# Two decoder layers with three token mixers: projections cut into parts between score pieces, a root moved to GpSimd, and a setup that works as x arrives

## The chip, the cores and the metric

The kernel runs on the 8 cores of one Trainium2 chip. Each core computes one of the 8 sequences of the batch, all of it, and the cores exchange nothing. The metric is the device time in microseconds (us) of the slowest core. A core has five engines that follow their own instruction streams and meet only at semaphores: TensorE (PE, matmuls into PSUM), VectorE (DVE), ScalarE (ACT), GpSimd (POOL) and SyncE (SP, which here only issues DMAs). Sixteen DMA engines per core carry all transfers and the DMA transposes.

## The reference, cut to what matters

```python
for l in range(2):
    h = rms_norm(x, norm_pre[l])                      # x: (2048, 1024) per core
    u = h @ w_in[l]                                   # 1024 -> 7328 columns, then split
    # mixer a: 4 heads, two score maps each, 128-wide v, T5 bias, all earlier keys
    s = einsum('bqhmd,bkhmd->bhmqk', q, k) * scale + bias
    w = softmax(s)[:, :, 0] - lam * softmax(s)[:, :, 1]
    oa = rms_norm(w @ v, da_subln[l]) * (1 - lam_init)
    # mixer b: 8 heads over latents of rank 256 and 128, rotary part, all earlier keys
    # mixer c: 8 heads in a window of 128 keys, with sinks and bias
    y = (sigmoid(g0) * ((oa * silu(a_z)) @ w_br_a[l]) + sigmoid(g1) * ((ob * silu(b_z)) @ w_br_b[l])
         + sigmoid(g2) * ((oc * silu(c_z)) @ w_br_c[l]))
    x = x + rms_norm(y @ w_out[l], norm_post[l])
    x = x + sigmoid(x @ w_ple_gate[l]) * (p[l] @ w_ple_proj[l])
```

## The kernel before, in words

A setup makes the rotary tables, the bias tables and the first normalised x, transposed, in `hT`. Then come, for each of the two layers, an attention stage, a merge stage (gates and the three output products) and an output stage; all engines meet at each stage's end (`stage_end`). The change touches the setup and the attention stage.

*The attention stage* is a list of 224 jobs (`JOBS`): mixer a has 4 heads of 16 jobs, one per tile of 128 queries, mixer b 8 heads of 16, mixer c 8 of 4. The query tiles of a head alternate between long and short (8, 0, 9, 1, ... 15, 7). A job of mixer a or b has score pieces of up to 1024 keys (`pieces`): four for a long tile of mixer a (two chunks, two maps), two for a short one; two and one in mixer b. The pieces use two pairs of PSUM banks in turn. For a piece TensorE multiplies (`scores`, L699) and adds the bias near the diagonal by a matmul with the identity (L703, L706). VectorE copies the piece to SBUF and keeps the row minimum of the negated scores (L1007), ScalarE takes the exponential (L850 for a, L856 for b), VectorE in mixer a joins the two maps (`merge`, L1020 to L1026), SyncE issues the DMA transpose of the probabilities, and 4 jobs later in a, 6 in b and c (`LAG`, `DUE`), TensorE multiplies them with v (`product`, L725, L733).

*Projections.* The columns of `u` that a head needs are made while the head before runs. A unit is one PSUM bank of a projection: `aq`, `ak` (8 matmuls of 512 columns), `av` (8 of 512), `az`, `bz`, `cz` (gates: two tiles of 8 matmuls of 256), `lat` (latents, 8 of 416), `kv`, `cv` (32 of 128), and the small `bq`, `bk`, `bv`. `UNITS` says which units belong to which head, `spread` deals them out over the head's pieces in proportion to keys seen, and `project` issues one unit as a whole behind a piece, into banks 6 and 7 in turn. ScalarE evacuates a unit (`finish`); GpSimd finishes gates (L1314 to L1329: products and sum), latents and rotary queries, and issues the weight loads for later units. On every engine the order is written out by hand, job by job, and followed strictly.

*The row scale of mixer a.* ScalarE copies the outputs of four tiles and sums their squares (`o_copy`). For each half of a head (eight tiles) VectorE then computes the reciprocal root by a Newton iteration on eight columns (`a_scale`, L1038 to L972), eight times in a layer, and GpSimd multiplies outputs, root and gate (`a_u`, L1401, L1409). SyncE transposes the head's result after that.

*The setup.* SyncE loads constants and 16 tiles of x; GpSimd meanwhile issues the first five weight loads. ScalarE squares the tiles (L900). VectorE computes all 16 roots at once (L1150 and on), then normalises tile by tile into two buffers (L1156) that SyncE transposes into `hT` (L1609). The bias tables need a row of 383 values per head that is stored to DRAM (L1604) and loaded back as a Toeplitz matrix (L1606); TensorE reverses it and VectorE makes twelve tables (L1164 to L1175), after the normalisation. Mixer c's tables are stored at the end (L1611).

## Time and profile before

| what | us |
|---|---|
| median of 3 runs | 2783.76 (2779.03 to 2784.77) |
| profiled execution | 2800.11 |
| its span on the slowest core (core 2) | 2798.5 |
| the other cores' spans | 2754.4 to 2795.4 |
| setup, first layer's attention, merge, output stage (core 2, about) | 118, 912, 260, 187 |
| PE, DVE, ACT, POOL busy in the span | 79%, 56%, 48%, 37% |

In the tables by stretch each engine's busy time is in us, with the number of its instructions behind it; PEclk is the share of TensorE's full clock that was granted; the DMA share is the mean busy share of the 16 DMA engines. PEld are the weight loads of TensorE.

### The profile page before, as it was taken

To read this page: it belongs to the slowest core of one execution; us is meant where nothing else is said; L and a number is where in the kernel's file an instruction comes from. 1 tells how busy PE (TensorE), PEld (TensorE's weight loads), DVE (VectorE), ACT (ScalarE), POOL (GpSimd) and SP (SyncE) were. 2 spreads that over 40 slices of the span, in tenths; PEclk is the share of its full clock that TensorE was granted. 3 is DMA by queue.
4 is the path that set the end of the run, shared out by engine and by line. 5 is a ranking of instruction groups with operands and counts; after the bars stand their busy time and mean duration, and the time that the engine had idled before them with its cause. 6 is when DMAs were issued, how large, how long until landed. Compare 5 with 4: busy or idle time off the path is not lost.

```text
span 2798.5 us, 47789 instructions; the slowest of 8 cores (2754.4 to 2798.5 us)
## 1 busy us (share of the span) xinstructions
PE 2216.8 (79%) x13908; PEld 1099.4 (39%) x14026; DVE 1566.6 (56%) x3302; ACT 1355.4 (48%) x2974; POOL 1039.5 (37%) x1574
## 2 busy tenths in 40 slices
PE   0388878867778979998987887878676798899998
PEld 0134434344446334443332434334353553344443
DVE  1447777877774552223562678677777556322255
ACT  2045556557775642222342555646677666222233
POOL 0005333364445014553561515234452530355343
PEclk9989889578898989998778887876788899899999
DMA  9523324439997974662853243342999788565345
GB/s 201 91 31 54 69 52 69 85 63 154 174 157 122 164 119 36 79 72 72 179 153 49 38 71 61 63 71 61 144 158 172 128 124 150 76 68 69 48 143 151
DMA packets 827576, 282.68 MB, mean 101 GB/s; under 512 B 782220, under 2 KB 811320, under 8 KB 826936
## 3 DMA queue, kind: packets, MB, share of 16 engines
q1 hardware_dynamic: 686648, 230.44, 41.3%
q0 software_dynamic: 140672, 49.16, 17.1%
q8 instruction: 119, 1.95, 0.3%
q14 instruction: 137, 1.12, 0.1%
HBM read 137.81 MB, written 25.18 MB: 58 GB/s over the span
## 4 chain that ended last, share of the span: by engine, by line
PE 52%; DVE 12%; issue 11%; DMA 9%; SPq 8%; POOL 4%; ACT 3%; DVEq 1%; POOLq 0%; ACTq 0%
PE ps L535 12%; DMA arena<-arena 7%; PE ps L542 6%; PE ps L609 5%; SPq L1496 5%; PE ps L699 5%; PE ps L622 4%; PE ps L581 4%; PE ps L554 4%; DVE arena L1007 3%; DVE arena L1026 3%; PE ps L703 2%; PE ps L615 2%; PE ps L678 2%; ACT arena L840 1%
## 5 line engine op out<-in xcount | busy, mean ns | idle before, releaser
L699 PE MATMUL ps<-arena 96*128 96x512 bf16 (+7 forms) x1280 | 431.5, 406 | 225.0 <-DVE arena L1007 214.5
L1007 DVE TENSOR_SCALAR_CACHE_REDUCE arena<-ps 128x1024 f32<-128x1024 f32 (+7 forms) x512 | 495.8, 989 | 200.5 <-PE ps L703 91.4
L850 ACT ACTIVATE arena<-arena 128x1152 f32<-128x1152 f32 (+15 forms) x256 | 306.1, 1201 | 150.7 <-DVE arena L1007 149.9
L535 PE MATMUL ps<-arena 128*128 128x512 bf16 x1504 | 362.9, 381 | 17.0 <-SPq L507 15.4
L856 ACT ACTIVATE arena<-arena 128x1152 bf16<-128x1152 f32 (+15 forms) x256 | 306.3, 1198 | 130.6 <-DMA arena<-arena 77.2
L1187 DVE SCALAR_TENSOR_TENSOR arena<-arena,ps 128x512 f32<-128x512 f32 x192 | 132.1, 688 | 384.2 <-ACT arena L910 382.0
L1007 DVE TENSOR_SCALAR_CACHE_REDUCE arena<-ps,arena 128x128 f32<-128x128 f32 (+7 forms) x256 | 208.6, 817 | 211.9 <-PE ps L706 115.8
L910 ACT ACTIVATE arena<-ps 128x512 f32<-128x512 f32 x192 | 114.6, 597 | 415.3 <-PE ps L542 415.3
L1314 POOL TENSOR_TENSOR arena<-arena 128x512 f32<-128x512 f32 x96 | 129.6, 1350 | 377.4 <-ACT arena L797 377.3
L609 PE MATMUL ps<-arena 128*128 128x512 bf16 x792 | 217.4, 423 | 62.9 <-SPq L507 24.8
L699 PEld LDWEIGHTS ps<-arena 64*128 64x128 bf16 (+1 forms) x1280 | 97.8, 101 | 388.0 <-issue 373.5
L622 PE MATMUL ps<-arena 128*128 128x256 bf16 x1536 | 207.7, 295 | 33.7 <-DMA arena<-w_in 22.7
L535 PEld LDWEIGHTS ps<-arena 128*128 128x128 bf16 x1536 | 150.8, 98 | 197.6 <-issue 18.4
L1026 DVE SCALAR_TENSOR_TENSOR arena<-arena 128x1152 bf16<-128x1152 f32 (+15 forms) x128 | 200.8, 1569 | 22.6 <-DVE arena L1022 21.7
L542 PE MATMUL ps<-arena 128*128 128x512 bf16 x752 | 195.7, 380 | 0.8
L622 PEld LDWEIGHTS ps<-arena 128*128 128x128 bf16 x1536 | 158.3, 106 | 70.8 <-issue 42.0
L1229 POOL DMA_DIRECT2D arena<-w_in x52 | 47.1, 911 | 321.4 <-PE ps L609 182.8
L733 PE MATMUL ps<-arena 128*128 128x64 bf16 x2176 | 118.3, 203 | 44.6 <-DMA arena<-arena 44.2
L1445 POOL TENSOR_TENSOR arena<-arena 128x512 f32<-128x512 f32 x64 | 81.7, 1276 | 191.3 <-DVE arena L1187 191.3
L840 ACT ACTIVATE arena<-ps,arena 128x256 bf16<-128x256 f32 x256 | 117.7, 471 | 68.3 <-DVE arena L986 61.7
L609 PEld LDWEIGHTS ps<-arena 128*128 128x128 bf16 x832 | 84.0, 107 | 165.4 <-issue 102.3
L733 PEld LDWEIGHTS ps<-arena 128*128 128x128 bf16 x2176 | 102.1, 105 | 103.7 <-issue 85.6
(177 smaller groups left out, 3739.4 us busy)
## 6 DMA issues: line engine op xcount, KB each, us to landing
arena<-w_in POOLq DMA_DIRECT2D x68, 256.0 KB, 6.8
arena<-x SPq DMA_DIRECT2D x32, 512.0 KB, 13.0
arena<-arena SPq DMA_TRANSPOSE x588, 3.6
x_scr<-arena SPq DMA_DIRECT2D x16, 512.0 KB, 3.2
arena<-x_scr SPq DMA_DIRECT2D x16, 512.0 KB, 4.3
out<-arena SPq DMA_DIRECT2D x16, 512.0 KB, 3.2
u_scr<-arena SPq DMA_DIRECT2D x14, 512.0 KB, 3.7
arena<-u_scr SPq DMA_DIRECT2D x14, 512.0 KB, 6.3
```

What stands on the lines that cost most here:

```text
L535: pe.matmul(PS(pg), WG[wb][:, kc, br, :], hT[:, kc, tb * 512:(tb + 1) * 512], start=kc == 0, stop=kc == 7)
L542: mm = pe.matmul(PS(pg + 1), WB[wb][:, kc, br, :], uT[:, UPLACE[br * 4 + kc], tb * 512:(tb + 1) * 512], start=kc == 0, stop=kc == 3)
L609: mm = pe.matmul(PS(b), w[:, kc, :], hT[:, kc, tb * 512:(tb + 1) * 512], start=kc == 0, stop=kc == 7)
L622: mm = pe.matmul(PS(b)[:, t2 * 256:(t2 + 1) * 256], hT[:, kc, t * 128:(t + 1) * 128], Wz[:, kc, :], start=kc == 0, stop=kc == 7)
L699: mm = pe.matmul(ps[:, 0:b - a], q, kr[hd % 2][p0:p0 + K, a:b], start=True, stop=True)
L733: mm = pe.matmul(PS(bank)[:, (n % 4) * 64:(n % 4 + 1) * 64], pt[:, j, :], vB[hd // 2][:, j, (hd % 2) * 64:(hd % 2 + 1) * 64], start=j == 0 ...
L840: ins = act.activation(out=dst[:, i4, :], in_=src[:, i4, :], func=AF.Exp, scale=-1.0, bias=mn4[:, n % 2, i4:i4 + 1], accum_out=dB[:, d_col ...
L850: ins = act.activation(out=buf[:, 0:N], in_=buf[:, 0:N], func=AF.Exp, scale=-1.0, bias=mn[:, 4 * (n % 4) + 2 * m + (last // 2):4 * (n % 4) ...
L856: act.activation(out=PB[slot4(n)][:, 0:N], in_=SB[s_slots(n)[0]][:, 0:N], func=AF.Exp, scale=-1.0, bias=mn[:, 4 * (n % 4) + last:4 * (n % ...
L1007: dve.tensor_scalar(out=buf[:, c0:c0 + w], in0=PSP((pair + 2 * p) % 4)[:, 0:w], scalar1=0.0, scalar2=start, op0=ALU.add, op1=ALU.min, accu ...
L1026: dve.scalar_tensor_tensor(out=PB[slot4(n)][:, 0:N], in0=b[:, 0:N], scalar=c, in1=a[:, 0:N], op0=ALU.mult, op1=ALU.add).then_inc(s_W.h, s_ ...
L1496: sp.dma_start_transpose(out=PT[pt_no(n)][:, 0:nb, :], in_=PB[slot4(n)][:, 0:nb * 128]).then_inc(s_PT[n % 4].h, s_PT[n % 4].mark(l, n, by=16))
```

## The change

It does five things.

1. `project` takes a part of a unit: `NPART` parts per kind (halves of the accumulation for `aq`, `ak`, `av`, `lat`; tiles for gates, `kv`, `cv`). `spread` deals out parts by `WEIGHT` instead of whole units by count.
2. Five `lat` units move from mixer a's head 2 to head 1, and the eight `bz` units of the first half from a's head 3 to b's head 0, where they are all dealt out over the first half of the head's keys.
3. `product` of mixer a is cut into thirds, one behind each of the pieces 1, 2 and 3 of a four-piece job; in all other jobs it stands behind the last piece, where it stood behind the first.
4. The row scale of mixer a (`a_scale`) goes from VectorE to GpSimd, into `a_u`, as single tensor operations (`pool_rsqrt`).
5. Setup: the norm roots are computed on GpSimd in four groups of four tiles as the squares come; VectorE makes four bias tables before each of the first three groups' normalisations; the normalised tiles have four buffers; the store and load of the Toeplitz rows go from SyncE's queue, behind x, to ScalarE's, ahead of its squares; the first five weight loads are issued by GpSimd after its second group.

```diff
-    ("a", 1): four("aq", 2) + four("ak", 2) + eight("az", 1),
-    ("a", 2): [("lat", t) for t in range(16)] + four("aq", 3) + four("ak", 3) + four("kv"),
-    ("a", 3): four("bq", 0) + four("bk", 0) + four("bv", 0) + eight("bz", 0),
-    ("b", 0): four("bq", 1) + four("bk", 1),
+    ("a", 1): four("aq", 2) + four("ak", 2) + eight("az", 1) + [("lat", t) for t in range(5)],
+    ("a", 2): [("lat", t) for t in range(5, 16)] + four("aq", 3) + four("ak", 3) + four("kv"),
+    ("a", 3): four("bq", 0) + four("bk", 0) + four("bv", 0),
+    ("b", 0): eight("bz", 0) + four("bq", 1) + four("bk", 1),
...
+NPART = dict(aq=2, ak=2, ck=2, cq=2, av=2, lat=2, az=2, bz=2, cz=2, kv=4, cv=4, bq=1, bk=1, bv=1)
+WEIGHT = dict(aq=10, ak=10, ck=10, cq=10, av=10, lat=9, az=11, bz=11, cz=11, kv=7, cv=7, bq=8, bk=3, bv=4)
...
+        total = sum(w for _, _, w in slots) * {("a", 0): 0.9, ("b", 7): 0.9, ("b", 0): 0.5}.get(hk, 1.0)
+        load = sum(WEIGHT[u[0]] for u, _ in parts)
...
-            due = min(len(units), int(math.ceil(len(units) * run / total)))
+            due = done
+            while due < len(parts) and spent + WEIGHT[parts[due][0][0]] / 2 <= load * run / total:
+                spent += WEIGHT[parts[due][0][0]]
+                due += 1
...
-        def project(u):
+        def project(u, part):
...
+            last = part == np_ - 1
+            kcs = range(8 * part // np_, 8 * (part + 1) // np_)
-            if pos >= 2:
+            if pos >= 2 and part == 0:
                 pe.wait_ge(s_ev.h, s_ev.at(l, ALLU[pos - 2]))
...
-                for j in range(i + 1):
+                for j in range((i + 1) * part // parts, (i + 1) * (part + 1) // parts):
...
-                if p == 0:
-                    for j in DUE.get(n, []):
-                        product(j)
+                for j in DUE.get(n, []):
+                    if JOBS[j][0] == "a" and np_ == 4:
+                        if p > 0:
+                            product(j, p - 1, 3)
+                    elif p == np_ - 1:
+                        product(j, 0, 1)
...
+        act.wait_ge(s_setv.h, s_setv.at("tv"))
+        act.dma_start(out=scr_d.ap(), in_=tvec[0:12, :]).then_inc(s_scr.h, s_scr.mark("t", by=16))
+        act.wait_ge(s_scr.h, s_scr.at("t"))
+        act.dma_start(out=Thk, in_=AP(scr_d, 0, [[1, 128], [383, 12], [1, 256]])).then_inc(s_scr.h, s_scr.mark("thk", by=16))
...
+        for g in range(4):
+            for hd in range(4 * g, min(4 * g + 4, 12)):
+                tables(hd)
...
+            dve.wait_ge(s_r0.h, s_r0.at(g))
+            for t in range(4 * g, 4 * g + 4):
+                if t >= 4:
+                    dve.wait_ge(s_h0[t % 4].h, s_h0[t % 4].at(t - 4))
+                dve.scalar_tensor_tensor(out=hn0[t % 4], in0=xall[t], scalar=stat[:, 16 + t:17 + t], in1=gpre0,
+                                         op0=ALU.mult, op1=ALU.mult).then_inc(s_hn.h, s_hn.mark(0, t))
...
+    def pool_rsqrt(pool, y, n, done, *key):
+        v = pv[:, 0:n]; c = pc[:, 0:n]
+        def step(ins):
+            ins.then_inc(s_ps.h, s_ps.mark())
+            pool.wait_ge(s_ps.h, s_ps.n)
+        step(pool.tensor_scalar(out=y.bitcast(I32), in0=v.bitcast(I32), scalar1=-0.5, scalar2=float(0x5f3759df), op0=ALU.mult, op1=ALU.add))
+        step(pool.tensor_scalar(out=v, in0=v, scalar1=-0.5, scalar2=None, op0=ALU.mult))
+        for it in range(3):
+            step(pool.tensor_tensor(out=c, in0=y, in1=y, op=ALU.mult))
+            step(pool.tensor_tensor(out=c, in0=c, in1=v, op=ALU.mult))
+            step(pool.tensor_scalar(out=c, in0=c, scalar1=1.5, scalar2=None, op0=ALU.add))
+            ins = pool.tensor_tensor(out=y, in0=c, in1=y, op=ALU.mult)
+            if it < 2:
+                step(ins)
+        ins.then_inc(done.h, done.mark(*key))
...
-            pool.wait_ge(s_ra.h, s_ra.at(l, hd, half))
+            pool.wait_ge(s_O.h, s_O.at(l, n // 4))
...
+            pool_rsqrt(pool, rsA[:, 8 * half:8 * half + 8], 8, s_ra, l, hd, half)
+            pool.wait_ge(s_ra.h, s_ra.n)
...
-        first_loads(pool, 0)
+        for g in range(4):
+            pool.wait_ge(s_sq.h, s_sq.at("x", 4 * g + 3))
+            pool.wait_ge(s_r0.h, s_r0.n)
+            pool.tensor_scalar(out=pv[:, 0:4], in0=stat[:, 4 * g:4 * g + 4], scalar1=1.0 / D_, scalar2=EPS, op0=ALU.mult, op1=ALU.add
+                               ).then_inc(s_ps.h, s_ps.mark())
+            pool.wait_ge(s_ps.h, s_ps.n)
+            pool_rsqrt(pool, stat[:, 16 + 4 * g:20 + 4 * g], 4, s_r0, g)
+            if g == 1:
+                first_loads(pool, 0)
```

## Rows read from the trace of the kernel before

**Rows 1.** Stretches (a's heads 0-3, b's 0, 1-6): PE, PEld, DVE, ACT, POOL, PEclk, DMA.
```profile
150.00:271.00 121.00, 102.84 (x576) 48.95 (x582) 75.26 (x154) 66.45 (x147) 40.93 (x31) 0.90 0.27 42
271.00:380.00 109.00, 82.66 (x499) 40.07 (x501) 86.03 (x171) 59.05 (x131) 45.40 (x36) 0.85 0.32 56
380.00:492.00 112.00, 90.07 (x593) 43.94 (x596) 81.43 (x185) 68.92 (x214) 34.18 (x34) 0.91 0.41 69
492.00:601.00 109.00, 82.98 (x476) 42.17 (x476) 85.10 (x171) 59.67 (x128) 44.71 (x56) 0.64 0.34 66
601.00:642.00 41.00, 25.41 (x183) 14.56 (x183) 29.64 (x76) 22.32 (x45) 18.14 (x36) 0.67 0.80 140
642.00:857.00 215.00, 160.43 (x1686) 103.23 (x1686) 152.94 (x407) 162.53 (x285) 93.52 (x199) 0.87 0.96 162
```

**Rows 2.** Groups by line, VectorE: busy and mean, then idle before, by releaser.
```profile
L1007 DVE TENSOR_SCALAR_CACHE_REDUCE arena<-ps 128x1024 f32<-128x1024 f32 (+7 forms) x512 | 495.8, 989 | 200.5 <-PE ps L703 91.4 <-PE ps L699 55.6 <-PE ps L706 32.6
L1007 DVE TENSOR_SCALAR_CACHE_REDUCE arena<-ps,arena 128x128 f32<-128x128 f32 (+7 forms) x256 | 208.6, 817 | 211.9 <-PE ps L706 115.8 <-PE ps L703 86.7 <-DVE arena L1007 0.8
```

**Rows 3.** Order of time (start, us): one row scale in a quiet stretch.
```profile
301.97 0.16 DVE L1038 SCALAR_TENSOR_TENSOR arena<-arena 128x8 f32<-128x8 f32 x1
...
305.65 1.22 DVE L1007 TENSOR_SCALAR_CACHE_REDUCE arena<-ps 128x1024 f32<-128x1024 f32 x1 [0.26 <-DVE arena L972]
```

**Rows 4.** The same, beside GpSimd's gate units: VectorE, GpSimd, TensorE.
```profile
353.58 1.22 DVE L1038 SCALAR_TENSOR_TENSOR arena<-arena 128x8 f32<-128x8 f32 x1
...
354.74 1.26 POOL L1314 TENSOR_TENSOR arena<-arena 128x512 f32<-128x512 f32 x1
...
365.54 1.01 PE L699 MATMUL ps<-arena 64*128 64x512 bf16 x2 [11.64 <-DVE arena L1007]
```

**Rows 5.** Order of time in the setup.
```profile
21.18 0.54 DVE L1147 COPY arena<-ps 12x383 f32<-12x383 f32 x1
...
32.41 1.86 SPq L1604 DMA_DIRECT2D scr<-arena  x1
...
52.34 0.39 SPq L1606 DMA_DIRECT2D arena<-scr  x1
52.64 1.06 ACT L900 ACTIVATE arena<-arena 128x1024 bf16<-128x1024 f32 x1 [1.87 <-DMA arena<-x]
...
57.61 0.17 DVE L1150 TENSOR_SCALAR arena<-arena 128x16 f32<-128x16 f32 x1 [35.89 <-ACT arena L900]
...
63.55 2.05 PE L519 MATMUL ps<-arena 128*128 128x256 f32 x4 [46.84 <-DMA arena<-scr]
...
94.16 2.48 DVE L1156 SCALAR_TENSOR_TENSOR arena<-arena 128x1024 bf16<-128x1024 f32 x2 [2.15 <-DMA arena<-arena]
```

**Rows 6.** The chain that ended last, at the setup's end.
```profile
113.67 3.85 DMA bc_scr<-arena
```

**Rows 7.** Order of time on GpSimd in layer 0's output stage: small operations, weight loads.
```profile
1340.02 0.19 POOL L955 TENSOR_SCALAR arena<-arena 128x2 int32<-128x2 int32 x1 [0.22 <-POOL arena L1472]
...
1345.23 4.48 POOL L1229 DMA_DIRECT2D arena<-w_in  x5 [0.56 <-POOL arena L968]
...
1358.01 1.07 POOL L1472 TENSOR_SCALAR arena<-arena 128x1 f32<-128x1 f32 x1
```

**Rows 8.** Order of time on GpSimd: gate units, then the products of a row scale.
```profile
562.29 1.27 POOL L1314 TENSOR_TENSOR arena<-arena 128x512 f32<-128x512 f32 x1 [25.91 <-ACT arena L797]
...
565.00 1.28 POOL L1314 TENSOR_TENSOR arena<-arena 128x512 f32<-128x512 f32 x1
...
621.48 2.04 POOL L1401 TENSOR_TENSOR arena<-arena 128x512 f32<-128x512 f32 x2
...
625.96 0.32 POOL L1360 TENSOR_TENSOR arena<-arena 128x64 f32<-128x64 f32 x1
```

**Rows 9.** Order of time on TensorE: one gate unit at either clock level.
```profile
203.88 3.62 PE L622 MATMUL ps<-arena 128*128 128x256 bf16 x16
...
351.98 1.92 PE L622 MATMUL ps<-arena 128*128 128x256 bf16 x16
```

More of the change, by code:

```diff
@@ L745, in product @@
                 o_free[bank] = (s_Od, (l, st, hd, s))
-            mm.then_inc(s_V.h, s_V.mark(l, n))
+            if part == parts - 1:
+                mm.then_inc(s_V.h, s_V.mark(l, n))
         for u in FIRST:
-            project(u)
+            for part in range(NPART[u[0]]):
+                project(u, part)
         for n in range(NSLOT):
@@ L866, in o_copy @@
             if s in (3, 11) and hd > 0:
-                act.wait_ge(s_nw.h, s_nw.at("rows", l, hd - 1, half))
                 act.wait_ge(s_ua.h, s_ua.at(l, hd - 1, half))
@@ L1090, in dve_attention @@
                 merge(n - 1)
-            for j in DUE.get(n - 2, []):
-                if JOBS[j][0] == "a" and j % 8 == 7:
-                    a_scale(j)
             for j in DUE.get(n - 1, []):
```

132 lines of the change are left out of this document (61 added, 71 removed).

## The prediction

> **What bounds the kernel now.** I read the busy times of the stretches first, then the groups of instructions with what ended their idle time, then the order of time where a wait was long. A layer's attention (some 900 us of the span, twice) has no single bound [rows 1]. In head 0 of the first mixer TensorE is busy 103 of 121 us and VectorE waits; in heads 1 and 3 VectorE is busy 86 of 109 and 85 of 109 us, TensorE 83 of each; in head 2 both have slack and ScalarE is busy 69 of 112. In heads 1 to 6 of the second mixer the 16 DMA engines are busy 96% of the time with transposes of probabilities, so nothing that this change does to the compute engines is worth much there.
>
> Two things stall the first mixer. VectorE's pieces (L1007) wait for the end of the bias matmuls (L703), 91.4 + 86.7 = 178 us in the whole run, 89 a layer [rows 2]: TensorE runs a whole projection and a whole product between two score pieces. And eight times a layer VectorE stops to work out the row scale of eight tiles: thirteen dependent operations on 8 columns. In a quiet stretch they hold it from 301.97 to 305.65, 3.7 us [rows 3]. Beside gate units that GpSimd finishes in operations of 1.26 us, the same instruction takes 1.22 us in place of 0.16, and TensorE stood 11.64 us for want of a free PSUM pair [rows 4]. In layer 0 six of the eight take 3.6 to 4.1 us, one 10.5 and one 7.5: 40 us.
>
> The setup before the first layer is one line: all of x squared, one root for 16 tiles at 57.61, normalisation from about 61 to 96.6, two tiles in 2.48 us after a wait of 2.15 us for a transpose, then the twelve bias tables, then a store of 3.85 us that ends at 117.5 [rows 5, 6].
>
> **The change, part by part.**
>
> *Setup.* The tables need the Toeplitz load. Its source is stored at 32.41, behind x on SyncE's queue, and is down only at 52.34; the load then takes until the first table matmul at 63.55, 11 us [rows 5]. Now ScalarE issues both as soon as VectorE has copied the row, 21.18 + 0.54 = 21.7 us. The trace has no store from that queue beside x: between 3.85 us (the last store, alone [rows 6]) and 20 us (32.41 to 52.34). I take 5, as it no longer stands behind the x loads of its own queue, so 27. The load took 11 us alone; beside x I take 15, with ends 11 and 22: 42. From then on VectorE has the tables, 113.7 - 96.6 = 17 us, and 16 normalisations at 1.24 us, 20 us, interleaved: 79. What it waits for is earlier: the squares take 1.24 us each (four from 52.64 to 57.61 [rows 5]), and 16 from 27 end at 47, if x is there, which it should be, since the five weight loads no longer run beside it. GpSimd's root is 15 steps; in a later stage 14 such operations take 4.65 us there (1340.02 to 1345.23 less 0.56 idle [rows 7]), 0.33 each, and as all of the new ones wait for the one before I take 0.36: 5.4 us a group. With the five weight loads in between (4.48 us to issue [rows 7]) the last group is ready at 47 + 5.4 + 4.5 = 57, while VectorE comes to it at about 74. With four buffers in place of two the 2.15 us waits for transposes go. After the last tile come its transpose, its issue and the store, 5.5 us: 84.5 instead of 117.9. The weight loads, moved from 1.6 us to about 45, now share the DMA engines with the transposes; I take 1.5 us off for that. Saved: 32. Ends: 39 (store 3.85, load 11) and 12 (20 and 22). ScalarE's wait for the store holds back only the squares, which have 17 us to spare before VectorE wants the last root.
>
> *Row scale on GpSimd.* VectorE loses 40 us a layer. Not all is time: where TensorE was the later one (head 0) the stall was cover. I count 70%, 28 us a layer, because TensorE idled in most of it (11.64 us around the 10.5 us one [rows 4]). Ends: 14 and 40. On GpSimd it becomes 18 steps of 0.36 us, 7 us with the waits ahead; slow steps there took 1.07 us [rows 7], which would make 19. GpSimd is busy 34 to 45 of 109 to 121 us in heads 0 to 3 [rows 1], so two more of 7 us a head fit. Queued behind it there are the finishing products of later projections, for which ScalarE waits (two buffers), and SyncE's transpose of the head's output, ahead of later probabilities' transposes. The scale starts as soon as the copied outputs are there, where it used to wait for VectorE, so at 7 us it ends no later than now.
>
> *Projections in parts, products in thirds.* No matmul is added. A unit of 1.9 us [rows 9] between two pieces becomes two of about 1 us, under VectorE's 1.2 us a piece. Of the 89 us of waits a layer I take a quarter, 22 us, since bias matmuls and evacuations still stand between pieces; ends 0 and 45. A later product is covered by its lag of four or six jobs. In the second mixer the product goes behind the second piece; the softmax of that job, which needs that piece too, comes later still, and the DMA engines bound it anyway: 0.
>
> *Units moved.* Five latent units go from head 2 to head 1: TensorE and ScalarE lose in one what they get in the other, 0. Gate units bz go from head 3 to the second mixer's head 0. Head 3 is left to VectorE, and beyond the two terms above I take 4 us off it. In head 0 of the second mixer VectorE's first scaling of outputs, ten jobs in, waits until GpSimd has finished the eighth. A unit there takes 2.7 us (from 562.29 to 565.00 [rows 8]); eight make 22. In that queue stands the last row scale, 7 us, and its products, 4.5 us (621.48 to 625.96 [rows 8]): 33.5 us. VectorE came there after about half of 41 us, 21 (70 of 136 key tiles). Added: 13 us, with ends 3 (if GpSimd starts ahead of VectorE) and 25 (if each scale step takes 1.07 us). The four query units behind them are covered by the other six jobs.
>
> A layer: -28 - 22 - 4 + 13 = -41, two layers -82; with the setup -32: -114. The profiled execution took 2800.1 us (span 2798.5): 2686. It lies 16.3 over the median of the runs, 2783.8, so the forecast is 2670.
>
> **Where the Trainium skill speaks against it.** VectorE's small operations take 1.22 us beside GpSimd's and 0.16 alone [rows 3, 4], and GpSimd's small ones 1.07 and 0.19 [rows 7]. The Trainium skill (GPSIMD Engine Reference, 1. Specifications) says that GpSimd's SBUF interfaces are shared with VectorE; the rows agree. The moved chain would then keep paying on the other side (rival B). The clock is granted at 0.64 and 0.67 where TensorE gets few projections (head 3, b's head 0) and at 0.85 to 0.91 in heads 0 to 2, which have many [rows 1]. The Trainium skill (Perfetto Trace Analysis, Matmul Optimizations) says that the engine scales power with utilization, so matmuls should run back to back in batches; the change cuts the batches (rival C).
>
> **The rivals.**
>
> A, larger: half of the 89 us go (45), the gate units cost 3, the setup gives 39. A layer: -28 - 45 - 4 + 3 = -74, in all -187: 2597. For it: VectorE idles over 20% of heads 1 to 3. Against: TensorE at 103 of 121 us in head 0 leaves little there.
>
> B, the wait moves to GpSimd: its steps take 1.07 us, the products wait for it, a third of the 28 us stays, pieces in parts give nothing, b's head 0 costs 13. A layer: -9 - 4 + 13 = 0; the setup -32: 2752. For it: the contended rows. Against: most of GpSimd's steps in rows 7 are short.
>
> C, slower: the bursts get so short that TensorE stays at 1.2 GHz through heads 0 to 2. 16 matmuls of a gate unit took 3.62 us at the lower level and 1.92 us at the upper [rows 9], 1.7 us more. Head 0 holds 32 units, head 1 then 21, head 2 then 23: +54, +36, +39 us, of which 20%, 30% and 18% is paid already (the mean clocks 0.90, 0.85, 0.91 [rows 1]): +100 a layer. TensorE's idle time there, 18 + 26 + 22 = 66 us, takes the first part; 34 us remain. Head 3 still gains 12 and b's head 0 costs 13 + 8 x 1.7 x 0.5 = 20. A layer +42, with the setup +52: 2836. It decides once the clock in heads 1 and 2 lies under about 0.6. Against: the lower level in head 1 stood behind VectorE's long stops, which go.
>
> **How the numbers follow.** Forecast 0.62 (its own range 2635 to 2715), A 0.16, B 0.16, C 0.06. Range 2605 to 2760: half of A, a third of B and all of C lie outside, 0.19 in all. About 0.2% is what a measurement of this kernel can tell from no change. A, B and the forecast are all faster; with a little for ends that meet: faster 0.91, same 0.03, slower 0.06.
>
> **What would show it.** Right: setup ends near 85 us; no stop of 3.7 us or more between a merge and the next piece on VectorE; heads 1 and 3 near 98 and 92 us; VectorE waits some 13 us for GpSimd's gate units in the second mixer's head 0. Wrong: the setup ends over 100; GpSimd is busy over 70% in heads 1 and 3, or SyncE waits for it (B); granted clock under 0.6 in heads 1 and 2 (C).

## The result, and the profile after

The changed kernel took 2757.6 us (median of five runs, 2754.7 to 2769.7) against 2784.8 of the kernel before in the same session: a ratio of 0.990, 95% interval 0.988 to 0.992. That is 27 us less, where 114 us were forecast; it lies inside the range (2605 to 2760), at its upper end, and near the number of rival B (2752). On the chip some executions have one half of the cores at a lower clock and last longer; they are left out of every comparison below.

The profiled execution of the changed kernel took 2757.6 us (span 2756.1, core 6). Its stretches answer to [rows 1]; the columns are the same.

```profile
125.50:246.80 121.30, 100.79 (x573) 47.86 (x579) 74.97 (x141) 67.03 (x147) 42.68 (x42) 0.93 0.27 42
246.80:346.00 99.20, 84.00 (x524) 42.00 (x525) 79.74 (x145) 61.35 (x148) 53.07 (x58) 0.91 0.40 67
346.00:462.70 116.70, 84.21 (x561) 40.52 (x564) 77.67 (x158) 66.33 (x197) 41.97 (x85) 0.87 0.35 62
462.70:552.80 90.10, 69.69 (x366) 32.31 (x366) 73.88 (x144) 51.44 (x112) 42.57 (x83) 0.56 0.43 79
552.80:616.40 63.60, 36.74 (x309) 24.36 (x310) 29.12 (x63) 33.73 (x65) 38.18 (x67) 0.70 0.58 101
616.40:826.00 209.60, 150.67 (x1666) 99.15 (x1664) 151.91 (x403) 157.36 (x277) 91.37 (x197) 0.87 0.93 158
```

Head 1 (second row) and head 3 (fourth) are at 99 and 90 us, as forecast. Head 0 is unchanged at 121, head 2 has grown from 112 to 117, and the second mixer's head 0 from 41 to 64. In the last one every engine is idle for some 40% of the time or more: the engines stand waiting for each other.

The setup did nearly what was forecast. In the order of time:

```profile
14.12 0.58 ACTq L920 DMA_DIRECT2D scr<-arena  x1
19.96 0.40 ACTq L922 DMA_DIRECT2D arena<-scr  x1
44.65 2.63 PE L534 MATMUL ps<-arena 128*128 128x256 f32 x5 [35.63 <-DMA arena<-scr]
...
72.75 10.15 DVE L1186 SCALAR_TENSOR_TENSOR arena<-arena 128x1024 bf16<-128x1024 f32 x8
...
85.08 0.53 SPq L1658 DMA_DIRECT2D bc_scr<-arena  x1
```

The store is down at 19.96 (before: 52.34 [rows 5]), the tables begin at 44.65 (forecast 42), VectorE has its last tile at 82.9 (forecast 79), and the store at the end is issued at 85.08. The attention's first matmul runs at 89.9.

The groups that answer to [rows 2], VectorE's score pieces, with the idle time before them:

```profile
L1034 DVE TENSOR_SCALAR_CACHE_REDUCE arena<-ps 128x1024 f32<-128x1024 f32 (+7 forms) x512 | 495.5, 988 | 248.8 <-PE ps L715 77.9 <-PE ps L719 77.2 <-PE ps L722 62.1
L1034 DVE TENSOR_SCALAR_CACHE_REDUCE arena<-ps,arena 128x128 f32<-128x128 f32 (+7 forms) x256 | 209.1, 817 | 212.8 <-PE ps L719 100.6 <-PE ps L722 99.4 <-DVE arena L1034 1.0
```

L719 is the bias matmul of mixer a (L703 before). The two waits on it are 77.2 + 100.6 = 178 us, what they were before (91.4 + 86.7). The parts were to take a quarter away. The idle time before all pieces of the first group rose from 200.5 to 248.8.

### The profile page after: what moved, and what is told of

It is laid out like the page before. It is cut to its first block, busy times and chain, and to the rows that moved or that the text cites. A ratio compares the mean times of both kernels' runs of the same rounds, so it can differ in the third digit from the quotient of the medians.

```text
span 2756.1 us, 47996 instructions; the slowest of 8 cores (2736.7 to 2756.1 us)
## 1 busy us (share of the span) xinstructions
PE 2165.7 (79%) x13908; PEld 1084.2 (39%) x14026; DVE 1515.7 (55%) x3082; ACT 1358.9 (49%) x2974; POOL 1132.8 (41%) x1922
## 3 DMA queue, kind: packets, MB, share of 16 engines
q0 software_dynamic: 140672, 49.16, 16.5%
## 4 chain that ended last, share of the span: by engine, by line
PE 46%; DVE 14%; issue 13%; POOL 8%; DMA 7%; SPq 6%; ACT 5%; DVEq 1%; POOLq 0%; ACTq 0%
PE ps L550 12%; PE ps L557 6%; PE ps L627 6%; DVE arena L1053 5%; PE ps L715 4%; DVE arena L1034 4%; SPq L1547 4%; DMA arena<-arena 4%; PE ps L596 3%; PE ps L569 3%; PE ps L719 2%; PE ps L694 2%; PE ps L633 2%; POOL arena L1345 2%; ACT arena L879 1%
## 5 line engine op out<-in xcount | busy, mean ns | idle before, releaser
L1034 DVE TENSOR_SCALAR_CACHE_REDUCE arena<-ps 128x1024 f32<-128x1024 f32 (+7 forms) x512 | 495.5, 988 | 248.8 <-PE ps L715 77.9
L715 PE MATMUL ps<-arena 96*128 96x512 bf16 (+7 forms) x1280 | 420.1, 399 | 175.1 <-DVE arena L1034 154.2
L550 PE MATMUL ps<-arena 128*128 128x512 bf16 x1504 | 362.8, 381 | 17.1 <-SPq L522 15.5
L1034 DVE TENSOR_SCALAR_CACHE_REDUCE arena<-ps,arena 128x128 f32<-128x128 f32 (+7 forms) x256 | 209.1, 817 | 212.8 <-PE ps L719 100.6
L627 PE MATMUL ps<-arena 128*128 128x512 bf16 x792 | 212.5, 410 | 78.4 <-SPq L522 36.4
L1345 POOL TENSOR_TENSOR arena<-arena 128x512 f32<-128x512 f32 x96 | 125.9, 1311 | 334.5 <-ACT arena L820 334.4
L550 PEld LDWEIGHTS ps<-arena 128*128 128x128 bf16 x1536 | 150.8, 98 | 198.0 <-issue 18.8
L557 PE MATMUL ps<-arena 128*128 128x512 bf16 x752 | 195.6, 380 | 0.8
L639 PEld LDWEIGHTS ps<-arena 128*128 128x128 bf16 x1536 | 151.2, 103 | 77.4 <-issue 47.8
L627 PEld LDWEIGHTS ps<-arena 128*128 128x128 bf16 x832 | 80.9, 104 | 169.7 <-issue 108.5
L1298 POOL DMA_DIRECT2D arena<-w_in x48 | 43.9, 914 | 228.3 <-SPq L522 186.4
L1260 POOL DMA_DIRECT2D arena<-w_in x52 | 47.5, 917 | 218.9 <-PE ps L627 179.2
L569 PE MATMUL ps<-arena 128*128 128x512 bf16 x502 | 119.1, 390 | 16.1 <-POOLq L522 9.3
```

The lines of the kernel that those rows point to most:

```text
L550: pe.matmul(PS(pg), WG[wb][:, kc, br, :], hT[:, kc, tb * 512:(tb + 1) * 512], start=kc == 0, stop=kc == 7)
L557: mm = pe.matmul(PS(pg + 1), WB[wb][:, kc, br, :], uT[:, UPLACE[br * 4 + kc], tb * 512:(tb + 1) * 512], start=kc == 0, stop=kc == 3)
L569: mm = pe.matmul(PS(2 * (t % 2) + half), y2[:, kc, t * 128:(t + 1) * 128], wout[:, kc, half * 512:(half + 1) * 512], start=kc == 0, stop=k ...
L627: mm = pe.matmul(PS(b), w[:, kc, :], hT[:, kc, tb * 512:(tb + 1) * 512], start=kc == 0, stop=kc == 7)
L639: mm = pe.matmul(PS(b)[:, part * 256:(part + 1) * 256], hT[:, kc, t * 128:(t + 1) * 128], Wz[:, kc, :], start=kc == 0, stop=kc == 7)
L715: mm = pe.matmul(ps[:, 0:b - a], q, kr[hd % 2][p0:p0 + K, a:b], start=True, stop=True)
```

## Where the time is, head by head

A head lasts from its first score piece on VectorE to that of the next head. All numbers are medians over the cores (four in e2, e19 and e20, six in e11) and the mean of the two layers, in us; "sum" is heads a0 to b7 of a layer. Left out of the sum is VectorE's idle time just before its first piece of mixer c: none in the kernel before and where units are whole, 2.8 to 3.6 us a layer in all kernels that cut them (changed, e1, e2, e4, e5, e8, e16, e18, e20). The attention's first piece comes at 152.4 us in the kernel before and at 122 to 124 in all others, which have the new setup.

| kernel | a0 | a1 | a2 | a3 | b0 | sum | run, ratio to before (95%) |
|---|---|---|---|---|---|---|---|
| before | 122.2 | 104.4 | 112.0 | 107.6 | 39.8 | 766.2 | 1 |
| changed | 121.4 | 97.6 | 115.2 | 90.2 | 62.5 | 763.4 | 0.990 (0.988, 0.992) |
| e1 bz back in a3 | 121.4 | 97.4 | 115.2 | 96.3 | 50.8 | 757.9 | 0.985 (0.977, 0.993) |
| e2 scale on VectorE | 127.3 | 107.5 | 115.8 | 95.2 | 56.8 | 780.0 | about 1 |
| e3 units whole | 117.4 | 99.4 | 112.2 | 92.3 | 57.0 | 759.2 | 0.982 (0.974, 0.990) |
| e4 products whole | 120.6 | 95.4 | 116.4 | 89.8 | 62.2 | 762.4 | 0.990 (0.987, 0.994) |
| e5 latents back in a2 | 121.4 | 96.8 | 127.5 | 90.2 | 61.3 | 774.7 | 0.998 (0.995, 1.001) |
| e7 setup + scale | 119.8 | 91.1 | 119.0 | 95.4 | 49.3 | 752.8 | 0.978 (0.974, 0.982) |
| e11 e7 + latents | 119.5 | 101.2 | 113.6 | 95.4 | 49.2 | 756.2 | 0.983 (0.977, 0.990) |
| e10 e11 + thirds | 117.2 | 99.8 | 113.0 | 96.3 | 49.1 | 752.8 | 0.981 (0.975, 0.988) |
| e12 e7 + thirds | 117.4 | 88.2 | 118.8 | 95.7 | 49.2 | 747.8 | 0.981 (0.978, 0.985) |
| e8 e12 + parts | 121.5 | 97.0 | 126.7 | 96.0 | 49.7 | 766.6 | 0.994 (0.992, 0.997) |
| e13 e7, two scales on VectorE | 120.4 | 92.6 | 116.4 | 95.2 | 42.8 | 745.0 | 0.982 (0.980, 0.985) |
| e14 e7, latents later | 119.1 | 91.8 | 128.6 | 94.7 | 49.7 | 762.2 | 0.987 (0.985, 0.989) |
| e15 e7 + third buffer | 114.4 | 90.6 | 109.2 | 95.5 | 49.1 | 736.0 | 0.970 (0.966, 0.975) |
| e16 changed + third buffer | 117.4 | 98.0 | 108.4 | 90.2 | 61.0 | 752.3 | 0.983 (0.980, 0.986) |
| e17 combined | 112.0 | 89.5 | 105.0 | 95.7 | 43.8 | 725.3 | 0.960 (0.957, 0.963) |
| e18 e17 + parts | 118.9 | 98.4 | 107.4 | 96.9 | 45.1 | 742.4 | 0.976 (two runs) |
| e19 e17, whole by weight | 114.2 | 100.2 | 107.0 | 102.6 | 39.8 | 744.2 | 0.977 (0.971, 0.984) |
| e20 e17, cut in place | 117.8 | 91.4 | 111.8 | 100.7 | 41.6 | 750.4 | 0.979 (0.973, 0.986) |

The ratio is that of the slowest core and varies more than the heads, so small steps are read from the heads. Along one path from the kernel before to the changed one (before, e7, e12, e8, e5, changed) each edit has its price per layer: scale -13.4, thirds -5.0, **parts +18.8**, gate units moved +8.1, latents moved -11.3; together -2.8. With the setup's 28 two layers make 34 us, where the slowest cores' runs show 27. Most of the difference is the wait before mixer c: with its 2.8 us the parts cost 21.7 a layer and the five prices come to 0, which leaves the setup's 28. That -13.4 is the scale's and not the setup's is read from the second layer, which the setup does not touch: its heads fell from 766.6 to 751.1.

## The experiments

**First: each edit undone by itself.** The theory was that the gain is given back on GpSimd's queue. The trace of the changed kernel has one stop of over 18 us in the second mixer's head 0. What the engines waited for from 570 to 602 us (in total, times, longest):

```profile
DVE arena L1034 <- PE ps L722: 22.7, 4, 18.3
...
PE ps L660 <- ACT arena L840: 13.6, 2, 11.7
...
ACT arena L840 <- POOL arena L1360: 14.5, 2, 12.3
```

and GpSimd in order of time there:

```profile
573.06 1.28 POOL L1345 TENSOR_TENSOR arena<-arena 128x512 f32<-128x512 f32 x1
...
575.79 0.20 POOL L1431 TENSOR_TENSOR arena<-arena 128x8 f32<-128x8 f32 x1
...
582.13 2.04 POOL L1444 TENSOR_TENSOR arena<-arena 128x512 f32<-128x512 f32 x2
584.38 2.26 POOL L1452 TENSOR_TENSOR arena<-arena 128x512 bf16<-128x512 f32 x2 [0.20 <-POOL arena L1444]
586.60 1.26 POOL L1345 TENSOR_TENSOR arena<-arena 128x512 f32<-128x512 f32 x1
...
592.94 0.34 POOL L1391 TENSOR_TENSOR arena<-arena 128x64 f32<-128x64 f32 x1
```

GpSimd never rests: gate units (L1345, L1360), the row scale (575.79 to 582.1), its products (L1444, L1452), two more gate units, the first query unit at 592.94. TensorE stands at a query unit (L660), whose bank ScalarE has not emptied (L840), because ScalarE waits for a buffer of GpSimd's; the next scores stand behind that, and VectorE waits 18.3 us for them.

e1, the gate units back (the second mixer's head 0 deals out its other units over the whole head again):

```diff
-    ("a", 3): four("bq", 0) + four("bk", 0) + four("bv", 0),
-    ("b", 0): eight("bz", 0) + four("bq", 1) + four("bk", 1),
+    ("a", 3): four("bq", 0) + four("bk", 0) + four("bv", 0) + eight("bz", 0),
+    ("b", 0): four("bq", 1) + four("bk", 1),
```

> The changed kernel, but the eight gate units bz stand in the first mixer's head 3 again. Theory F (the funnel: in the second mixer's head 0 TensorE stands at a query unit behind ScalarE, which stands behind GpSimd's gates, row scale and queries, one stop of 18 us): that head goes from 61 back to about 43 us, head 3 from 90 to about 97, so some 11 us a layer and the run about 2735. Rival (the gate units cost the same wherever they stand): head 3 goes back to about 108, head 0 of the second mixer to 43, and the run stays within 5 us of 2757.

Head 0 of the second mixer fell by 12 (to 51, not 43), head 3 grew by 6: 5.5 a layer, half of what was expected. Some 8 us remained there after the gate units had gone.

e2, the scale back on VectorE, with `a_scale` as before:

```diff
-            pool_rsqrt(pool, rsA[:, 8 * half:8 * half + 8], 8, s_ra, l, hd, half)
-            pool.wait_ge(s_ra.h, s_ra.n)
+            pool.wait_ge(s_ra.h, s_ra.at(l, hd, half))
...
+                if JOBS[j][0] == "a" and j % 8 == 7:
+                    a_scale(j)
```

> The changed kernel, but the row scale of the first mixer is worked out on VectorE again. Theory F (the scale on GpSimd is worth its 28 us a layer in heads 1 and 3, but gives some back in jobs 32, 33 and 40 of head 2, where latents queue behind it): jobs 32, 33 and 40 shrink from 42 to about 25 us in all, heads 1 and 3 grow by 8 to 12 each: 0 to +10 us a layer, the run 2757 to 2775. Rival (the move of the scale did nothing, its time was cover): heads 1 and 3 stay within 3 us and the run is at or below 2757. Rival (the scale is worth all that was forecast): +28 a layer, 2813.

Heads 0 and 1 grew by 6 and 10, head 3 by 5, head 0 of the second mixer fell by 6: 16.6 a layer, between the readings of 0 to 10 and of 28, and head 2 did not move. The four cores of the table took at best 2783 us.

e3, whole units, dealt out by count as before, in the heads where the changed kernel has them:

```diff
-            after[(n, p)] = parts[done:due]
+            after[(n, p)] = [(u, k) for u in units[done:due] for k in range(NPART[u[0]])]
```

> The changed kernel, but each projection unit is issued as a whole again, dealt out by count as before; the units stay in their new heads. Theory F (parts do shorten the waits of VectorE, and the head 2 and the second mixer's head 0 hide it): the run is 20 to 40 us longer, 2777 to 2797, with heads 1 and 3 longer by 5 us or more. Rival (parts give nothing, the waits for the bias matmuls stay the same 89 us a layer): within 5 us of 2757.

Faster, by 4.2 a layer, 7 with the wait before mixer c: neither theory had that sign.

e5, the latents back:

```diff
-    ("a", 1): four("aq", 2) + four("ak", 2) + eight("az", 1) + [("lat", t) for t in range(5)],
+    ("a", 1): four("aq", 2) + four("ak", 2) + eight("az", 1),
```

> The changed kernel, but all sixteen latent units stand in the first mixer's head 2 again. Theory F (the early latents meet the row scale of head 1 in GpSimd's queue: GpSimd waits 16.7 us for a latent's transpose, then works 12 us on the scale and its products, with ScalarE behind it): jobs 32 and 33 go from 24 to about 9 us, head 1 gets 5 us shorter, the rest of head 2 takes some 8 longer: 10 to 15 us a layer, the run 2727 to 2737. Rival (the stop is the row scale's own and falls on whichever unit is there): jobs 32 and 33 stay over 16 us and the run is within 8 us of 2757.

The theory's step fell: head 2 grew by 12 and head 1 hardly shrank. The five latents were not the trouble; in this kernel they relieve head 2; what they relieve it of was not followed.

**Second: built up instead of taken down.** e4 has `product` whole behind the first piece again:

```diff
-                    if JOBS[j][0] == "a" and np_ == 4:
-                        if p > 0:
-                            product(j, p - 1, 3)
-                    elif p == np_ - 1:
-                        product(j, 0, 1)
+                    if p == 0:
+                        product(j, 0, 1)
```

The others combine these edits: e7 has those of e1, e3, e4 and e5, which leaves the setup and the scale; e11 those of e1, e3 and e4; e10 those of e1 and e3.

> The changed kernel, but a product of the first mixer is issued as a whole behind the first piece of its job again, as before. Sums of the heads so far: the scale is worth 21 us a layer in the first mixer's heads and costs 6 in the second mixer's head 0, the latents brought forward 12, the gate units cost 5, the parts 4; that is 18 a layer, and 3 arrived. Theory T (the thirds cost the missing 15, most of it in head 2, where TensorE's product now stands behind more latents): head 2 goes from 116 to about 104, the run to about 2730. Rival (thirds do what they were meant to, and the missing 15 come from terms that don't add up): heads 1 and 3 grow by 3 or more, the run is 5 to 20 us longer than 2757.

> The kernel before with two of the five edits: the new setup and the row scale on GpSimd (units whole and in their old heads, products whole). The scale by itself is disputed. By the heads of the run with the scale on VectorE it is worth 6, 10, 0 and 5 us in heads 0 to 3 and costs 6 in the second mixer's head 0, 15 a layer: with the setup's 28 the run is about 2726. As forecast before (28 a layer): 2700. Rival (it is worth nothing unless the projections are cut): 2756.

> The changed kernel with its gate units bz back in head 3 and its units whole; the latents forward, the thirds, the scale and the setup stay. If what the two gave one at a time adds up (5 and 4 us a layer, both together 19 a run): 2738. If the two save the same wait (the second mixer's head 0, which both shorten): 2745 to 2750.

> The kernel before with three of the five edits: the setup, the row scale on GpSimd and the five latents in head 1 (units and products whole, bz in head 3). Theory T (thirds cost 15 a layer in head 2): 30 us under the run with the thirds, about 2710, and head 2 at 100 to 104 us. Rival (thirds cost nothing): the same time as that run, about 2738.

e4 changed nothing: the thirds neither cost 15 nor helped in the changed kernel. e7, with two of the five edits, took 2726 to 2734 us and beat the changed kernel by 28: the other three edits together cost time. e11 (2732 to 2765 us) came out with e10 (2732 to 2754), where 30 us less were expected if the thirds cost 15. It was slower than e7: without parts the early latents cost 3 to 4 a layer. In e10 the two gains add up, as its first reading said: 10.6 a layer, against 5.5 and 4.2 one at a time.

e7 is where the scale can be read by itself. Heads 0, 1 and 3 gain 2.4, 13.3 and 12.2: 28 us, the forecast's number for all heads. Head 2 loses 7.0 and head 0 of the second mixer 9.5. In head 2 of the first layer, job 33 takes 12.2 us in place of 2.6, and job 41 13.2 in place of 7.0; in the second mixer's head 0, job 74 9.0 in place of 3.4. What was waited for in the stretch of job 33 (e7, core 3, 334 to 358 us):

```profile
DVE arena L1041 <- ACT arena L867: 9.5, 1, 9.5
...
ACT arena L819 <- POOL arena L1345: 11.3, 1, 11.3
...
PE ps L644 <- ACT arena L823: 4.9, 1, 4.9
```

and GpSimd there in order of time:

```profile
338.68 2.04 POOL L1438 TENSOR_TENSOR arena<-arena 128x512 f32<-128x512 f32 x2
340.99 3.33 POOL L1446 TENSOR_TENSOR arena<-arena 128x512 bf16<-128x512 f32 x2 [0.26 <-POOL arena L1438]
...
347.15 1.26 POOL L1345 TENSOR_TENSOR arena<-arena 128x512 bf16<-128x512 f32 x1 [0.20 <-POOL arena L1342]
```

Read from the bottom of the second fence: the last gate unit of head 1 (L1345) is finished at 348, as the row scale and its products (to 344.3) stood ahead of it. ScalarE wants to empty a latent (L819) into the same buffer and waits 11.3 us; the exponentials (L867) come after it in ScalarE's order, and VectorE's merge (L1041) waits 9.5 us for them. The buffers are two, and at job 33 GpSimd's chain was put where they run out.

**Third: take away what makes it wait.** All start from e7. e12 adds the thirds. e13 gives two of the eight scales back to VectorE (jobs 31 and 63, whose scales stood in jobs 41 and 74). e14 moves the latents behind units that GpSimd doesn't touch. e15 adds a third pair of buffers for `az` and `lat` units, in the space of `kvT`, which is free until the end of head 2:

```diff
# e13
+            if n in (31, 63):
+                pool.wait_ge(s_rv.h, s_rv.at(l, hd, half))
+            else:
...
# e14
-    ("a", 2): [("lat", t) for t in range(16)] + four("aq", 3) + four("ak", 3) + four("kv"),
+    ("a", 2): four("aq", 3) + four("ak", 3) + [("lat", t) for t in range(16)] + four("kv"),
...
# e15
+    TR.append([vf32(o_kvT, 512), vf32(o_kvT + 2048, 512)])
...
+        TBUF[u_] = i_ % 3 if u_[0] in ("az", "lat") else i_ % 2
...
-                act.wait_ge(s_post.h, s_post.at(l, TMPU[TPOS[u] - 2]))
+                act.wait_ge(s_post.h, s_post.at(l, TPRED[u]))
```

> Scale and setup alone, but two of the eight row scales of a layer (the second half of head 1, and of head 3) go back to VectorE. Theory Q (on GpSimd a scale costs nothing but where units of ScalarE queue behind it: the stops in job 41 and in job 74): jobs 74 to 78 fall from 19 back to about 13 us, jobs 40 to 42 from 31 to 27, against about 3.6 and 2.7 us on VectorE in jobs 37 and 69: 3 to 4 us a layer, the run about 2722. Rival (those stops come from the queries' and latents' own chains): jobs 41 and 74 stay over 9 us and the run is 5 to 12 us over 2729.

> Scale and setup alone, but in head 2 the eight units aq and ak, which GpSimd doesn't touch, come ahead of the sixteen latents. Theory Q: at job 33 ScalarE has no latent to evacuate while GpSimd is at the row scale, so job 33 falls from 12 to about 4 us; the stop at job 41 stays; head 2 about 112, the run 2715 to 2722. Rival (the late latents hold up the chain to the rotary keys and the first queries in head 3): head 3 grows by 8 or more and the run is 2735 or more.

> Scale and setup alone, with a third pair of buffers between ScalarE and GpSimd for the gate units and latents of the first mixer. Theory Q (ScalarE's softmax stands behind an evacuation that waits for GpSimd two units back, 11.3 us in job 33 and 9.7 in job 41): jobs 33 and 41 fall from 12 and 13 to about 8 and 9, heads 0 and 1 gain 1 or 2: 8 to 10 us a layer, the run about 2712. Rival (SyncE's latents' transposes behind the softmax set the pace whatever the buffers): both jobs within 1 us, the run within 4 us of 2729.

> The kernel before with three of the five edits: the setup, the scale on GpSimd and the thirds (units whole and in their old heads). In the pair with the latents forward the thirds gave 4 to 7 us a layer. If that is their own: 5 a layer under the 2729 of scale and setup, 2719. Rival (they only helped where latents stood in head 1): 2729.

e13: job 41 fell to 6.4 and job 74 to 3.4 us, 7.7 a layer, twice what was expected, against 3.5 and 5.2 us more on VectorE in jobs 37 and 69. That is read from the heads; its whole runs, 2732 and 2736 us, are no faster than e7's, where 2722 was expected.

e15: job 33 fell to 3.3; 16.8 a layer, again twice the expectation, 5.4 of it in head 0. In the stretch of job 33 VectorE no longer waits for ScalarE (e15, core 3, 335 to 354 us: VectorE's waits are 1.7 us in all):

```profile
ACT arena L826 <- POOL arena L1352: 6.1, 1, 6.1
```

ScalarE still waits 6.1 us, but later, when its exponentials are out. That confirms the missing buffer at job 33. It was not what stood behind the other two stops. Job 41 fell to 4.5 us, but job 42 rose from 11.2 to 21.2. SyncE waits there: the transpose of head 1's output needs the products of the row scale, and the transposes of probabilities and latents stand behind it in SyncE's order. In the kernel before (core 2, 405 to 440 us), in e7 (core 3, 385 to 422) and in e15 (core 3, 375 to 410):

```profile
SPq L1532 <- POOL arena L1409: 0.7, 1, 0.7
...
SPq L1577 <- POOL arena L1446: 6.3, 1, 6.3
...
SPq L1584 <- POOL arena L1453: 10.8, 1, 10.8
```

Over the eight cores this wait is at most 0.7 us in the kernel before, 6.3 to 7.8 in e7, 9.9 to 10.2 in the changed kernel and 10.1 to 10.8 in e15. In e13 and e17, where VectorE has this scale, it is at most 0.7 again, and jobs 41 and 42 together take 18.3 and 15.4 us (24.4 in e7, 25.7 in e15). At job 74 VectorE's first scaling of outputs waits for the products of the last row scale itself, 4.8 to 6.3 us on the eight cores of e7 and as long in e15, not at all in the kernel before and e17 (e7, core 3, 575 to 592 us):

```profile
DVE arena L1069 <- POOL arena L1446: 5.2, 1, 5.2
```

Nor is all of the 16.8 shown to be the moved scale's: no run has the third pair with every scale on VectorE, and head 0, which had gained by the move, gained 5.4 more.

e14 tells the limit of moving units: job 33 fell to 3.3 as well, but head 2 grew by 10, at another place than its rival said. The late latents end late, and `kv` waits for their roots (core 2, 419 to 462 us):

```profile
ACT arena L829 <- DVE arena L1107: 11.0, 1, 11.0
...
POOL arena L1362 <- DMA arena<-arena: 32.2, 5, 12.1
```

e12: thirds 5.0 a layer by the heads, as expected; its whole runs (2721 to 2738 us) don't show it against e7's (2726 to 2734).

**Fourth: is it the buffers, and what of the parts?** e16 is the changed kernel with e15's buffers. e17 is e12 with the edits of e13 and e15; e18 is e17 with its units in parts by weight, as the changed kernel has them. e8 is the changed kernel with the edits of e1 and e5, that is e12 with parts.

> The changed kernel, whole, with the third pair of buffers between ScalarE and GpSimd for gate units and latents of the first mixer. Theory Q (the gain that the scale, the thirds and the latents should have brought stood behind two buffers): head 0 falls from 121 to about 115, head 2 from 115 to about 107, the second mixer's head 0 stays at 62 (its gate units have no third pair): 14 a layer, the run about 2730. Rival (the third pair helped only because units stood whole): within 5 us of 2757.

> Setup, scale on GpSimd for six of eight halves (second half of heads 1 and 3 on VectorE), thirds and the third pair of buffers; units whole and in their old heads. If the terms add up (thirds 5 a layer, the two scales 8, on the 2693 of the run with three buffers): 2667. If the scales and the buffers cure the same stop in head 2: 2675 to 2680.

> The combined kernel (setup, mixed scale, thirds, third pair of buffers) with its projections in parts dealt out by weight, in their old heads. As forecast (parts take a quarter of the waits, 22 us a layer, once nothing else stops the engines): 2625. Theory Q' (parts only move where a unit's evacuation falls and shorten no wait, since two pairs of PSUM banks cover a whole unit): within 5 us a layer of the combined kernel, 2660 to 2680. Rival (parts cost, because a unit's bank and its evacuation come later): over 2685.

> The changed kernel with both unit moves undone (latents in head 2, bz in head 3) and two pairs of buffers: against the run with setup, scale and thirds this is parts and nothing else. From the single runs (latents back +11.5, bz back -5.5 a layer): 2757 + 12 = 2769, so parts would cost 20 us a layer here, all of it in head 2, where it is 125 to 128 against 118. Rival (the unit moves don't add up and parts cost no more than the 4 us of the run with whole units): 2730 to 2740.

e16: 11.1 a layer came back with the third pair in the changed kernel (expected 14), in heads 0 and 2; the second mixer's head 0 stayed at 61, as said. e17 puts together what helps: 2669.5 to 2676.1 us, 4.0% under the kernel before and about 3% under the changed one; it is the fastest kernel here. Its time lies between its two readings. e18 and e8 are the parts alone, with three pairs of buffers and with two: +17.1 and +18.8 a layer (+20 and +22 with the wait before mixer c), so the buffers did not hide a gain. e18's comparable runs, 2711 and 2726 us, lie where its last rival said (over 2685). VectorE's waits in the second group, the pieces of the second chunk, show it, grouped by line as in [rows 2]; e17:

```profile
L1040 DVE TENSOR_SCALAR_CACHE_REDUCE arena<-ps,arena 128x128 f32<-128x128 f32 (+7 forms) x256 | 208.7, 817 | 138.5 <-PE ps L725 66.1 <-PE ps L728 58.7 <-DVE arena L1040 1.3
```

and e18:

```profile
L1042 DVE TENSOR_SCALAR_CACHE_REDUCE arena<-ps,arena 128x128 f32<-128x128 f32 (+7 forms) x256 | 209.1, 817 | 201.6 <-PE ps L727 100.5 <-PE ps L730 87.8 <-DVE arena L1042 0.8
```

63 us more in these pieces and 28 us less in those of the first chunk (247.6 and 219.9). About half of the 63 stands behind the second mixer's bias matmul (58.7 and 87.8), whose heads 1 to 6 grew no longer (217 and 212 us). In the first mixer's four heads alone, as the mean of the cores, VectorE waits for TensorE 34.6 us a layer before second-chunk pieces in e17 and 49.5 in e18, before those of the first chunk 46.1 and 45.0: 14 of the 19 us that these heads lost. By `spread`, whole units stand behind 19 of the 64 second-chunk pieces of a layer's first mixer, halves behind 35. These pieces take VectorE less time than the others, and TensorE has the bias matmuls there on top. Job 18 (its second chunk is 256 wide, 0.48 us on VectorE) on TensorE, in order of time in e17:

```profile
248.85 1.67 PE L633 MATMUL ps<-arena 128*128 128x512 bf16 x7
251.17 0.27 PE L721 MATMUL ps<-arena 64*128 64x256 bf16 x1 [0.64 <-DVE arena L1040]
```

and in e18:

```profile
248.64 1.01 PE L723 MATMUL ps<-arena 64*128 64x512 bf16 x2 [2.82 <-DVE arena L1042]
249.58 1.89 PE L635 MATMUL ps<-arena 128*128 128x512 bf16 x4
251.40 1.03 PE L723 MATMUL ps<-arena 64*128 64x512 bf16 x2
...
252.87 1.91 PE L635 MATMUL ps<-arena 128*128 128x512 bf16 x4
```

With whole units one gap of the job holds a unit and TensorE is ahead again (it waits 0.64 us for VectorE). With halves, pieces one, two and three each have one, and VectorE waited 1.95 and 1.19 us at the pieces after the last two. The two jobs are not alike in clock: TensorE ran at a granted clock of 1.00 in e17 (247 to 254.6 us) and of 0.50 in e18 up to 254.7. So the 1.95 is in part the clock's; the 1.19 came after it had risen.

The last pair asked whether the cut or the place does it. e19 keeps units whole but deals them by weight to the nearest piece (and, in the second mixer's head 0, over its first half); e20 keeps the places by count and puts the second half of each unit behind the next piece:

```diff
# e19, against the changed kernel's spread
-        parts = [(u, k) for u in UNITS[hk] for k in range(NPART[u[0]])]
+        parts = [(u, 0) for u in UNITS[hk]]
...
# e20, against the spread of before
+                k0 = NPART[u[0]] if last or u[0] == "av" else (NPART[u[0]] + 1) // 2
+                now += held + [(u, k) for k in range(k0)]
+                held = [(u, k) for k in range(k0, NPART[u[0]])]
```

> The combined kernel (units whole and dealt by count: 2670; in parts dealt by weight: 2711) with units whole but dealt by weight, to the nearest piece. Theory W (where the units stand decides: by weight more of them fall behind the third and fourth piece of long jobs, where VectorE waits longest): about 2705. Theory C (the cut decides: half a unit behind each of two pieces delays two pieces): about 2670 to 2675.

> The combined kernel with each unit in the place that the deal by count gives it, but cut: its first half stays behind that piece, its second half goes behind the next piece (av units stay whole). Theory C (the cut decides): VectorE waits about 17 us a layer longer, the run about 2705. Theory W (the place decides): within 6 us of 2670. As the change meant it (shorter stretches between pieces shorten VectorE's waits): 2640 or less.

Each alone costs as much as both: +18.9 and +25.1 a layer (e18: +17.1). In the first mixer's four heads the three lose alike, 22, 20 and 19 us (e19, e20, e18); what e20 loses beyond that lies in the second mixer. VectorE's wait before second-chunk pieces is alike too, 48.0, 48.8 and 49.5 us a layer. Both put more work behind these pieces, but the count does not set the price: 23 of them hold some in e19, 35 in the others. There is a second wait, that of e18's last rival: a bank that is emptied later. In the first mixer's heads TensorE waits for ScalarE 3.5 us a layer in e17, 6.3 in e19, but 12.6 and 16.4 in e18 and e20, where units are cut. So most of where the time goes is shown, why place and cut each cost it is argued, and which of the two would matter with the other mended is open.

## Why the prediction was wrong, point by point

*Setup, forecast -32:* right in mechanism, -28 measured. The term that was short is the Toeplitz load beside x: 24.7 us from issue to first matmul (19.96 to 44.65), where 15 were taken and 22 was the bound. The store, down 7 us sooner than taken (19.96, not 27), made up for most of it.

*Row scale, forecast -28 a layer:* measured -13.4. This is the first failing step. Heads 0, 1 and 3 gained 28, but that was forecast for all heads, so the equal number is chance. The chain on GpSimd took 7.1 us in the changed kernel (median of 128; some 8 in e7), as worked out. The step failed at two sentences: that two more of 7 us a head fit, as GpSimd was busy for under half of the time, and that at 7 us the scale ends no later than now. The prediction named what stands behind it (finishing products for which ScalarE waits, two buffers; SyncE's transpose) and put no price on it: 16.5 us a layer net, 7.0 in head 2 and 9.5 in the second mixer's head 0. In e7 ScalarE waits 11.3 us for a buffer at job 33, SyncE 6.3 to 7.8 us for the products ahead of jobs 41 and 42 where it had waited 0.7, and VectorE about 5 at job 74. Busy time was the wrong view; the questions were how long GpSimd could be away before ScalarE ran out of buffers, which is two units, and who waits for the end of the chain.

*Parts and thirds, forecast -22 a layer:* measured +18.8 and -5.0, and this is the larger failing step. The quarter was a guess at a share of a wait. Its bounds went from 0 to -45 and excluded a loss without a reason for it. The wait was read as TensorE standing too long between two pieces. The runs show the opposite: with parts VectorE's wait before second-chunk pieces of the first mixer rose from 34.6 to 49.5 us a layer. That whole units leave most gaps free, and that two pairs of PSUM banks take up one late piece, is the reading that fits; no run tests it by itself.

*Gate units to the second mixer, forecast -4 + 13 = +9:* +8.1. The sum is right by luck, the mechanism not: in the changed kernel VectorE was not held by its first scaling but by scores behind TensorE's query unit, which the prediction had called covered. The wait that the prediction meant is there without the gate units, in e7's job 74.

*Latents, forecast 0:* -11.3 in the changed kernel, +3.4 without parts (e7 to e11). An edit that moves work from a stretch with a stop to one without is not free, in either direction.

*b1 to b6, forecast 0:* as said, their DMA share is 0.93, and their sum 209.6 in place of 215.

*Rivals:* B came near the number, and had its mechanism in part: the wait did move to GpSimd, and SyncE waits for it, which was one of B's signs; but its steps were short (0.20 us as a rule), a half and not a third of the scale's gain stayed, and the parts cost time that B did not have. C did not come: the clock in heads 0 to 2 was granted at 0.93, 0.91 and 0.87 (0.90, 0.85, 0.91 [rows 1]). What the clock did in single jobs is told below.

The forecast added its terms as if each were alone. The errors per layer: scale 14.6 too much, parts and thirds 35.8 too much, latents 11.3 too little, bz 0.9 too little: 38.2, so -2.8 in place of -41, or 0 with the wait before mixer c. That the time lies inside the range at all is no merit of the sum: the range reached up to rival B.

## What to carry to other kernels

Before work is moved to an engine that looks free, count the buffers between it and the engine that feeds it, and look at what stands in order behind its result: the price of a chain of 7 us was what others waited for it, not its share of busy time. Finer interleaving cost time here: more of the work came to stand behind the short pieces, and banks were emptied later. Look at the shortest pieces, not only at the mean wait. When an edit gains less than its own stretch shows, add the edits one at a time from the kernel before: taking them out one at a time gave the wrong order here (latents, thirds), as the price of each hung on which others were there.

## What the runs showed of the hardware

A third pair of buffers was worth more than any edit of the change: 16.8 us a layer, 33.6 a run, where the setup gave 28. The Trainium skill (Perfetto Trace Analysis, Optimization Strategy) says that the same gap repeating on an engine can mean that buffers are short; the trace agrees at job 33, 12.2 us with two pairs and 3.3 with three; at job 41 the stop went on to job 42.

After a rest TensorE's clock was low. In e18 it was busy 0.12 us of 2.9, and the 6.1 us that followed ran at a granted clock of 0.50, 1.2 GHz, before it rose to 0.96; four matmuls of 512 columns took 1.89 us there and 1.04 us after. The Trainium skill (Perfetto Trace Analysis, Matmul Optimizations) says that the engine scales power with its utilization; these rows agree; the mean clock of heads 0 to 2 is nearly the same in e17 (0.94, 0.92, 0.90) and e18 (0.92, 0.90, 0.91). The columns are those of the stretches above:

```profile
245.70:248.60 2.90, 0.12 (x3) 0.00 (x0) 2.61 (x5) 0.95 (x3) 1.29 (x2) 0.98 0.00 0
248.60:254.70 6.10, 6.06 (x17) 1.66 (x17) 4.28 (x9) 0.86 (x4) 0.00 (x0) 0.50 0.48 91
254.70:262.00 7.30, 6.86 (x49) 3.39 (x49) 4.29 (x15) 6.03 (x19) 0.00 (x0) 0.96 0.02 5
```

GpSimd's small operations beside VectorE were slow less often than [rows 7] had let fear: in the changed kernel the chain of 18 took 6.3 to 9.3 us (medians of its sixteen places in a run), most steps 0.20, single ones up to 2.4. A store issued from ScalarE's queue while x was loading was down 5.8 us after its issue, against 20 us behind x on SyncE's [rows 5].
